# Sums made on GpSimd ahead of the averages of the second layer norm

## The edit

GpSimd adds up the squares of tiles 0 to 5 in `sq_sum` (five additions) and the deviations of tiles 4 and 5 in `dev_sum` (one addition), after its last share of the taps and its last mask. TensorE averages tile 6, the sum and tile 7, for the deviations and for the squares, where it averaged each tile by itself. Both buffers are those of the first norm, and so are the two semaphores, whose counts go on. `TAIL` is 7, `KT` 8, `HALF` 4, `OWN` 128.

```diff
-        def deviation(kt):
+        def deviation(kt, first=False):
             pe.wait_ge(conv_done, kt + 1)
-            return average(ps[:, 2, 0:OWN], conv[:, kt, :], kt == HALF, kt == KT - 1)
-
-        def square(kt):
-            pe.wait_ge(csq_done, max(kt - HALF + 2, 1))
-            return average(ps[:, 0, 0:OWN], csq[:, kt, :], kt == 0, kt == KT - 1)
-
-        deviation(HALF)
-        for kt in range(HALF):
-            square(kt)
-        for kt in range(HALF + 1, TAIL):
-            deviation(kt)
-            square(kt - 1)
-        square(TAIL - 1)
+            return average(ps[:, 2, 0:OWN], conv[:, kt, :], first, kt == KT - 1)
+
+        def square(kt, first=False):
+            pe.wait_ge(csq_done, kt - HALF + 2)
+            return average(ps[:, 0, 0:OWN], csq[:, kt, :], first, kt == KT - 1)
+
+        deviation(TAIL - 1, True)
+        pe.wait_ge(dev_summed, 3)
+        average(ps[:, 2, 0:OWN], dev_sum[:, 0:OWN], False, False)
+        square(TAIL - 1, True)
+        pe.wait_ge(sq_summed, KT - 2 + KT - 3)
+        average(ps[:, 0, 0:OWN], sq_sum[:, 0:OWN], False, False)
         deviation(TAIL).then_inc(cshift_ready, 1)
         square(TAIL).then_inc(cvar_ready, 1)
 ...
+        pool.wait_ge(csq_done, 1)
+        nc.gpsimd.tensor_add(sq_sum[:, 0:OWN], csq[:, 0, :], csq[:, 1, :]).then_inc(sq_summed, 1)
+        for kt in range(2, TAIL - 1):
+            if kt == HALF + 1:
+                pool.wait_ge(conv_done, HALF + 2)
+                nc.gpsimd.tensor_add(dev_sum[:, 0:OWN], conv[:, HALF, :], conv[:, HALF + 1, :]).then_inc(dev_summed, 1)
+            pool.wait_ge(csq_done, max(kt - HALF + 2, 1))
+            pool.wait_ge(sq_summed, KT - 2 + kt - 1)
+            nc.gpsimd.tensor_add(sq_sum[:, 0:OWN], sq_sum[:, 0:OWN], csq[:, kt, :]).then_inc(sq_summed, 1)
         centre_half(conv, own_shift, OWN, cstd_done, ccentred_pool)
```

## What the kernel has to compute

```python
def layer_norm(x, g, b):
    mu = jnp.mean(x, axis=-1, keepdims=True)
    var = jnp.mean(jnp.square(x - mu), axis=-1, keepdims=True)
    return (x - mu) * lax.rsqrt(var + LN_EPS) * g + b

def conformer_conv_mixer(h, w_in, dw_w, dw_b, ln_g, ln_b, w_out):
    a, g, z = jnp.split(h @ w_in, 3, axis=-1)
    y = a * jax.nn.sigmoid(g)
    y = depthwise_conv_centered(y, dw_w, dw_b)            # 31 taps
    y = jax.nn.silu(layer_norm(y, ln_g, ln_b))            # the norm that is changed
    return (y * jax.nn.silu(z)) @ w_out

# layer 1: x = layer_norm(ALPHA * x + gate * conformer_conv_mixer(h, ...), ln_g[1], ln_b[1])
```

## The kernel as it stood

| | |
|---|---|
| time, median of 3 runs | 502.8 us |
| time of the profiled execution | 503.11 us |
| span of its slowest core | 501.4 us |
| PE busy | 460.6 us, 92% |
| DVE busy | 337.7 us, 67% |
| ACT busy | 246.0 us, 49% |
| POOL busy | 142.7 us, 28% |
| share of the chain that ended last | PE 72%, DVE 9%, POOL 5% |

### Its profile

The page is one execution under the profiler, slowest core; times in us unless marked ns, Lnnn a source line. Parts: engine busy times, 40 slices in busy tenths (PEclk is TensorE's granted clock), DMA queues, the critical chain, the costliest instruction groups (busy, mean ns, idle before and its releaser), DMA issues.

```text
span 501.4 us, 8066 instructions; the slowest of 8 cores (493.7 to 501.4 us)
## 1 busy us (share of the span) xinstructions
PE 460.6 (92%) x3230; PEld 427.2 (85%) x3230; DVE 337.7 (67%) x456; ACT 246.0 (49%) x432; POOL 142.7 (28%) x108
## 2 busy tenths in 40 slices
PE   2397779999799999999999999999999999999992
PEld 2397769988689989988988988998998999999992
DVE  0354746478898678778957959965847344999634
ACT  2564855125644444463553463642545317788332
POOL 0667260211151111142102114111102524764113
PEclk9998789999999999999999999999999999999997
DMA  7898595026345122237113036202105995788201
GB/s 216 282 287 255 175 282 219 1 84 209 113 181 172 41 86 85 70 113 270 53 43 127 1 125 243 94 0 85 43 0 136 306 356 197 252 258 255 69 2 42
DMA packets 21204, 73.08 MB, mean 146 GB/s; under 512 B 2736, under 2 KB 4144, under 8 KB 21040
## 3 DMA queue, kind: packets, MB, share of 16 engines
q1 hardware_dynamic: 21168, 72.58, 43.8%
HBM read 72.05 MB, written 0.52 MB: 145 GB/s over the span
## 4 chain that ended last, share of the span: by engine, by line
PE 72%; DVE 9%; POOL 5%; issue 5%; DMA 4%; ACT 3%; SPq 0%; POOLq 0%; ACTq 0%; DVEq 0%
PE keep_ps L308 21%; PE keep_ps L1172 16%; PE keep_ps L299 15%; PE keep_ps L338 6%; PE keep_ps L370 4%; PE keep_ps L316 3%; DMA at_unit<-in_w_shift 3%; PE keep_ps L359 2%; DVE at_prob L845 2%; DMA at_unit<-in_w_scale 2%; POOL at_straight L776 2%; PE keep_ps L1258 1%; DVE at_weight L839 1%; POOL at_turned L776 1%; POOL at_prob L755 1%
## 5 line engine op out<-in xcount | busy, mean ns | idle before, releaser
L308 PE MATMUL keep_ps<-at_wv_hi,at_h_hi 128*128 128x256 f32 x320 | 92.3, 288 | 0.0
L308 PE MATMUL keep_ps<-at_wv_lo,at_h_hi 128*128 128x256 f32 x320 | 91.0, 284 | 0.0
L308 PE MATMUL keep_ps<-at_wv_hi,at_h_lo 128*128 128x256 f32 x320 | 91.0, 284 | 0.0
L830 DVE TENSOR_REDUCE at_peak<-keep_ps 79x1 f32<-79x1280 f32 x32 | 47.5, 1486 | 55.7 <-PE keep_ps L338 55.7
L629 ACT ACTIVATE at_prob<-keep_ps,at_peak 79x1280 f32<-79x1280 f32 x28 | 37.2, 1327 | 76.1 <-DVE at_peak L830 40.6
L755 POOL TENSOR_SCALAR at_prob<-at_prob,at_weight 79x1280 f32<-79x1280 f32 x16 | 21.4, 1338 | 149.2 <-DVE at_weight L839 148.8
L308 PEld LDWEIGHTS keep_ps<-at_wv_hi,at_h_hi 128*128 128x128 f32 x320 | 61.9, 193 | 0.8
L308 PEld LDWEIGHTS keep_ps<-at_wv_hi,at_h_lo 128*128 128x128 f32 x320 | 62.2, 194 | 0.0
L308 PEld LDWEIGHTS keep_ps<-at_wv_lo,at_h_hi 128*128 128x128 f32 x320 | 61.5, 192 | 0.0
L299 PE MATMUL keep_ps<-at_h_hi,at_wk_hi 128*128 128x512 f32 (+1 forms) x192 | 50.6, 373 | 6.8 <-DVE at_h_lo L818 6.7
L1172 PE MATMUL keep_ps<-cf_h,cf_unit 128*128 128x158 f32 (+1 forms) x384 | 49.3, 290 | 0.5 <-ACT cf_h L1349 0.5
(11 more groups left out here) (197 smaller groups left out, 914.0 us busy)
## 6 DMA issues: line engine op xcount, KB each, us to landing
cf_unit<-in_w_f SPq DMA_DIRECT2D x40, 512.0 KB, 5.0
at_unit<-in_mod_t SPq DMA_DIRECT2D x32, 512.0 KB, 4.5
at_unit<-in_w_f SPq DMA_DIRECT2D x16, 512.0 KB, 3.8
st_xs<-in_x_t SPq DMA_DIRECT2D x8, 640.0 KB, 7.5
at_unit<-in_w_scale SPq DMA_DIRECT2D x8, 512.0 KB, 6.1
at_unit<-in_w_shift SPq DMA_DIRECT2D x8, 512.0 KB, 6.4
at_kv_raw<-in_w_k SPq DMA_DIRECT2D x8, 512.0 KB, 5.2
at_kv_raw<-in_w_v SPq DMA_DIRECT2D x8, 512.0 KB, 4.5
```

Of the source, the lines that this page charges most:

```text
L308: last = nc.tensor.matmul(out, h[:, kt, tok], w[:, kt // 4, cols], start=(kt == 0 and part == 0), stop=(kt == KT - 1 and part == 2))
L830: nc.vector.tensor_reduce(peak[0:QROWS, s:s + 1], ps[0:QROWS, bank:bank + 3, :].rearrange("p b n -> p (b n)")[:, 0:LT], AX.X, ALU.max, neg ...
```

## Measured

Run time went down by 0.64%.

| | before | after |
|---|---|---|
| time, median | 504.25 us (9 runs) | 500.26 us (9 runs) |
| ratio after to before | | 0.9936, 95% interval 0.9913 to 0.9960 |
| time of the profiled execution | 503.11 us | 498.58 us |
| span of its slowest core | 501.4 us (core 4) | 496.9 us (core 7) |
| mean span of the 8 cores | 496.6 us | 495.6 us |

What follows compares the result with a forecast made beforehand. The prediction took TensorE to bound the kernel where the change acts. Removing six averages gave 502.8 - 1.3 = 501.5 us, with a range of 500.4 to 502.9 us.

Steps and rivals of the forecast that it cites:

- The term of 1.34 us: TensorE, second layer norm: six of twelve averages go, at 0.223 us apiece, removing 1.34 us from the chain that ended last.
- all of it comes through to the end: After the averages: shift, variance, root and gate products hang on the last average or TensorE, so all should move up together.
- About 2.8 us, perhaps 4 with gaps: GpSimd, idle for 12.00 us: six added 128x128 additions, sums there by 465, before TensorE asks at 468.45.
- hardly 0.1 us: TensorE at tile 7: its square is done at 469.26, the four averages ahead run until about 469.34, so no wait.
- The forecast way to a slower kernel: Additions stretch VectorE's reduction of tile 6 by about 4 us; averages start 2 us late, about 503.5 us; over 2% slower: 0.01.

## Looking back

### Why the prediction was right, and why the first comparison showed more

- **The main cause.** TensorE makes six averages of the second layer norm in place of twelve. They took 1.36 us in place of 2.68 on the chain that ended last, and every core's stretch from the end of the first norm to its own end went from 84.3 to 84.4 us down to 83.0 to 83.2 us. With the fewer averages alone, the additions and the tiles that they sum left out, the kernel took 0.9972 of the time before (0.9953 to 0.9991); with the additions alone, 1.0011 (0.9997 to 1.0024). The gain is TensorE's and the additions cost nothing that was measured.
- **The term of 1.34 us (six averages at 0.223 us each) was right.** The trace gives 2.68 - 1.36 = 1.32 us. The forecast that all of it comes through to the end was right too. With twelve averages more, in front of the twelve of before, they took 5.36 us for 2.68 and the stretch was 2.7 us longer (mean of the cores), with the whole kernel at 1.0042 (1.0021 to 1.0062).
- **The additions were ready in time.** About 2.8 us, perhaps 4 with gaps, was forecast; they took 4.06 us and were over 4.03 us before TensorE's first average. 1.0 us of the difference is one addition, which ran beside VectorE's product of the taps and took 1.44 us in place of 0.45.
- **TensorE went on without a visible pause at tile 7, and with little to spare.** The prediction gave the square of tile 7 hardly 0.1 us, but counted it against the fifth average, which reads the tile itself; the square is read by the sixth. After the change the tile was done at 465.80 us and the square at 466.14; in TensorE's own timeline the fifth average starts at 466.05 and the sixth at 466.27, so 0.25 and 0.13 us were left. The size of the margin thus came out near the forecast by luck, for two errors offset each other: one average too few in front of the square, and starts taken from the chain, which puts them some 0.16 us late. The sixth average took 0.41 us where the other five took 0.39, and 0.40 or 0.41 on every core. That is the 0.02 us between the measured 1.36 and 6 x 0.223 = 1.34; whether it is a wait for the square is not shown. One more average (0.22 us) taken from in front of the square would use up the 0.13 us.
- **The forecast way to a slower kernel did not occur.** It was that the additions stretch VectorE's reduction of tile 6. The reduction took 4.42 us before, with the change, and with the additions alone.
- **The size.** Forecast was 1.3 us of 502.8 (0.27%), 501.5 us with a range from 500.4. The first comparison, nine executions of each kernel, gave 500.26 us, 0.14 us below that range, and a ratio that is 0.64% lower (0.40% to 0.87%), whose interval doesn't hold 0.27%: it is some 1.9 us more than the averages account for. The same changed kernel, run again beside the kernel before on one chip, gave 0.26% (0.05% to 0.48%), which is 501.5 us from 502.8, and the mean span of its cores was 498.69 - 497.27 = 1.42 us shorter. So the extra 1.9 us did not come back.
- **Where the extra lay.** In the first two traces the slowest cores were 3.59 us apart already at 80 us of the span, where the two programs do the same work, while the average core reached the end of the first norm at 412.3 us before and at 412.6 us after. It is the first trace of the changed kernel that stands apart: there the latest core begins its last long run of value products at 80.66 us, against 84.25 in the trace before and 83.1 to 86.0 in the four traces taken later, of the additions alone, the averages alone, twelve averages more, and the changed kernel again (83.83). The executions that the ratios compare say the same: their mean is 503.5 us for the kernel before and 503.7 in the repeat, but 500.3 us for the changed kernel and 502.3 in the repeat. Why no core of it was late the first time is open, and a difference between chips is not excluded, for the record names only the chip of the repeat; the change doesn't touch that part, and the repeat gives no sign that it brings this about. The change's own worth is 1.3 to 1.4 us.

### What to carry to other kernels

Where one engine runs without a pause, as TensorE did here, small operations removed from it can be worth their full time, if what they feed or wait for stays ahead: price one (here 0.223 us) from the row, count, and look for the last arrival. An idle engine with 4 us to spare was a free place for the work that replaced them, even at 0.45 us an addition against 0.223 us an average. For a gain of 0.3% compare fixed places of the trace on every core, or the mean of the cores' spans; the time of the slowest core carries the scatter of the opening, which here was larger than the gain.

### What the runs showed of the hardware

- **An addition on GpSimd took three times as long beside a VectorE product, and the product no longer than before.** An addition of 128x128 on GpSimd took 0.45 us while VectorE reduced, and 1.44 us when it was issued at 457.83 us, beside VectorE's product of two tensors (457.74 to 458.96 us). The product took 1.22 us, and 1.21 or 1.22 us on every core of the kernel before. On every core of this trace the group with the long addition took 2.64 or 2.65 us for three and the product 1.21 or 1.22. No run moved the product away from the addition, so the cause is read from the overlap alone. The timeline of GpSimd after the change, cut to that addition:

```profile
457.83 1.44 POOL L1484 TENSOR_TENSOR cf_sq_sum<-cf_sq_sum,cf_csq 128x128 f32<-128x128 f32 x1
```

  The Trainium skill, GPSIMD Engine Reference, section Specifications, says that GpSimd's SBUF interfaces are shared with VectorE, with contention when VectorE's instruction has two SBUF inputs. This trace agrees for the addition's 1.44 us, and for the reduction, which has one input and beside which the next ones took 0.45 us. That section doesn't say which engine is held up; here only GpSimd's instruction was longer, and VectorE's had begun first, by 0.09 us.
- **The same kernel differs between comparisons by as much as the change is worth.** The changed kernel's mean span of the cores was 495.90 us over nine runs in the first comparison and 497.27 us over eight in the second, and within one execution the cores' spans can lie over 6 us apart (493.7 to 500.0 us in the profiled one of the second).
